# A two-block transformer layer: hits of the threshold search added on TensorE, bias rows made in the Fourier stage

## The chip, the cores and the metric

One core of a Trainium2 chip runs the whole program in one launch. The metric is the device time of one execution in microseconds. Before the change three runs took 3625.68, 3630.4 and 3633.86 us, a median of 3630.4 us.

## The reference: what is computed

Two blocks follow each other on 2048 tokens of 1024 channels, all in float32. The first block is a dilated window attention with a gated short convolution. The second block has three parts that matter here:

- The normalised and modulated input is projected to `u` (512 channels for the Fourier mix), `q` (8 heads of 64), `k` and `v` (2 heads of 64).
- The Fourier mix takes a two-dimensional Fourier transform of `u` over the 2048 tokens and, within each group of 64 channels, over the channels; its real part goes through a 64x64 matrix per group. Beside it runs a windowed attention whose logits get a learned bias: `rel_bias` is a table of 32 buckets by 8 heads, and the bias depends on the distance of key and query alone.
- An expert layer: each of 16 experts chooses the 256 tokens with the highest affinity to it (`aff`, the softmax of the router over the experts), runs them through two input matrices and one output matrix, and adds the weighted results back.

```python
aff = jax.nn.softmax(jnp.einsum('bsd,de->bse', h, w_router), axis=-1)
g, idx = lax.top_k(aff.transpose(0, 2, 1), cap)      # cap = 256 of 2048 tokens, for each of 16 experts
...
bias = rel_bias[t5_bucket(rel)]                       # by key position minus query position
```

## The kernel before

Tokens are cut into 16 tiles of 128 (`NT`), channels into chunks of 128 partitions (`P`). The program is a chain of stages, each a class with one method for each engine (`pe` TensorE, `act` ScalarE, `dve` VectorE, `pool` GpSimd, `sp` the queue that issues most DMAs). Every engine runs its own list in program order and waits on semaphores (`wait_ge`). At the end of a stage each engine waits for all semaphores of the stage (`all_done`), so no work of a stage starts before the one ahead is complete. There is no planner: `walk()` of a stage writes out the order, and each engine's method goes through that order, if nothing else is written there.

**MixIn** (lines 1409 to 1746) normalises the tokens tile by tile, transposes them (L1521) and projects them. For a tile `qkv` makes q, k and v in two banks; for every second tile `u` makes the four chunks of u for 256 tokens; `heads` transposes the normalised q and k (L1549, L1552). Float32 products are made of three products of split numbers (L171 to L173). Six PSUM banks are used in turn by `qkv`, `u`, `heads` and, once, at tile 8, by `rows`. ScalarE copies each chunk of u into one of two tiles (L1615) and waits, before it writes one again, for the landing of the store that last read it. SP issues the stores of v, u, q and k and the loads of the tiles ahead, all in one queue and in the order of `walk()`.

**The bias rows.** `FourierTables` holds the tables of the Fourier stage, loaded during MixIn (L1794), among them `hot` (33 x 512: for each of 512 relative positions the bucket as a one, with the sign turned, and a last row that marks positions outside the window) and `rb` (33 x 8: the bias table and a row of ones). `pe_rows` (L1799) multiplies them: 8 heads x 512 positions. `dve_rows` (L1803) copies the product over `hot`, and `sp_rows` (L1807) stores it to `s_bias` in memory as 8 x 128 x 512, each head's row 128 times, by one DMA with a broadcast source. In the Fourier stage `windows.sp_load` (L1840) reads it back with a step one element short of a row, so that partition i gets the row shifted by i. The windowed attention uses it after the Fourier stage.

**Fourier** (lines 1854 to 2082) works on four chunks of 128 channels of u. `fold` on VectorE (L2037 to L2039) adds and subtracts mirrored tokens into one pair of tiles `eo`, which must be free again before the next fold. TensorE multiplies the folded chunk with the channel matrices (L1956, four groups of four products, and one small product of a single token, L1960, called mid), ScalarE copies the result (L2017, L2020). `transform` on TensorE makes four products over the tokens in the order D, B, C, A (L1973) and a small one, `half` (L1980 to L1983), behind D; ScalarE copies D, half and B, VectorE adds up and writes the mixed rows (L2048 to L2062). All eight banks are used in turn; a bank is waited for until its last reader is done, and the mid product of fold c + 2 meets the bank of half of transform c, which VectorE frees with its last write of that transform. The order is fold 0, fold 1, transform 0, fold 2, transform 1, fold 3, transform 2, transform 3, on TensorE, ScalarE and VectorE alike. SP loads u chunk by chunk into two buffers, then the bias; the loads of chunks 2 and 3 wait until the fold that used the buffer is done. POOL's own queue loads k, v and the first q of the attention (`pool_load`).

**The threshold search** (`dve_search`, L2774 to L2803, and `Experts.pe`, L2616 to L2624) finds for each of the 16 experts the bit pattern of the 256th largest affinity, two bits in each of 15 rounds. `aff` lies as 128 partitions x 16 experts x 16 tiles. A round makes three candidates for each expert (`cand`), compares all 256 affinities of a partition with them (`hit`, 3 x 256 bf16), adds the 16 tiles of each expert up (`cnt`, 48 numbers), has TensorE add the partitions by a product with ones, tests whether the sums reach 256 (`step`) and puts the bits that hold into the threshold (`grow`, `thr`). Each step waits for the last. Behind the search VectorE works out the slots, picks the tokens of the first experts and splits their weights, and the experts begin.

Of the kernel before, what the change touches and what calls it, by code (L numbers as in the profile page):

```python
# [1408 lines left out]
class MixIn:  # L1409
# [3 lines left out]
    def __init__(self, core, wide, wide_in, tables):  # L1413
# [22 lines left out]
        for kind, t in self.walk():  # L1436
# [8 lines left out]
            elif kind == "rows":  # L1445
                self.use["rows", t] = len(self.free)
                self.free.append(("rows", 1))
# [24 lines left out]
    def walk(self):  # L1472

        yield "h", 0
        yield "weights", 0
        yield "h", 1
        for t in range(NT + 1):
            if 1 <= t < NT - 1:
                yield "h", t + 1
            if t == NT // 2:  # L1480
                yield "rows", 0
            if t < NT:
                yield "qkv", t
            if t % 2:
                yield "u", t // 2
            if t >= 1:
                yield "heads", t - 1
# [3 lines left out]
    def pe(self, w):  # L1491
        for kind, t in self.walk():
            if kind == "h":
                self.pe_to_h(w, t)
            elif kind == "rows":
                self.tables.pe_rows(w, self.pe_bank(w, "rows", t))
# [7 lines left out]
    def pe_bank(self, w, *use):  # L1504
        i = self.use[use]
        if i >= 6:
            kind, n = self.free[i - 6]
            w.wait_ge({"qn": self.qn_out, "u": self.u_out, "scaled": self.scaled, "rows": self.tables.rows_out}[kind], n)
# [119 lines left out]
    def dve(self, w):  # L1628
# [4 lines left out]
        for kind, t in self.walk():  # L1633
# [6 lines left out]
            elif kind == "rows":  # L1640
                self.tables.dve_rows(w, self.banks[self.use["rows", t] % 6])
# [61 lines left out]
    def sp(self, w):  # L1703
# [13 lines left out]
        for kind, t in self.walk():  # L1717
# [4 lines left out]
            elif kind == "rows":  # L1722
                self.tables.sp_rows(w)
# [25 lines left out]
class FourierTables:  # L1749
# [19 lines left out]
    def signals(self, s):  # L1769
        self.clear, self.loaded = s.take("f_clear", 2), s.dma("f_tables_in", 14)  # L1770
        self.rows_prod, self.rows_out, self.rows_st = s.take("rows_product", 1), s.take("rows_out", 1), s.dma("rows_stored", 1)
# [23 lines left out]

    def pe_rows(self, w, bank):

        w.wait_ge(self.loaded, 14)
        w.e.matmul(bank[0:NH2, :], self.rb, self.hot, start=True, stop=True).then_inc(self.rows_prod.h, 1)  # L1799

    def dve_rows(self, w, bank):
        w.wait_ge(self.rows_prod, 1)
        w.e.tensor_copy(self.hot[0:NH2, :], bank[0:NH2, :]).then_inc(self.rows_out.h, 1)  # L1803

    def sp_rows(self, w):
        w.wait_ge(self.rows_out, 1)
        w.e.dma_start(self.core.s_bias, self.hot[0:NH2, :].unsqueeze(1).broadcast_to([NH2, P, 4 * P])).then_inc(self.rows_st.h, 16)  # L1807
# [46 lines left out]
class Fourier:  # L1854
# [7 lines left out]
    def __init__(self, core, mixT, tables, windows):  # L1862
# [4 lines left out]
        NCH, NB = self.NCH, self.NB  # L1867
        self.cwt = [sb(f"f_cw{i}", [P, NCH, P]) for i in range(2)]
# [11 lines left out]
        for i in range(2):  # L1880
            self.use["cw", i] = len(self.free)
            n_act += 1
# [29 lines left out]

        self.u_in = [s.dma(f"f_u{i}_in", NCH // 2) for i in range(2)]
# [15 lines left out]
    def pe(self, w):  # L1929
        t = self.t  # L1930
        for i in range(2):
# [3 lines left out]
            end.then_inc(self.cw_prod.h, 1)  # L1935
        for kind, c in self.walk():
# [129 lines left out]
    def pool(self, w):  # L2066
        self.windows.pool_load(w)
# [436 lines left out]
class Experts:  # L2504
# [6 lines left out]
    ROUNDS = 15  # L2511
# [5 lines left out]
    def __init__(self, core):  # L2517
# [7 lines left out]
        self.hit, self.cnt = sb("hit", [P, 3, W], BF16), sb("cnt", [P, 3 * NE], BF16)  # L2525
# [43 lines left out]
        self.chosen = s.take("chosen", 2 + 7 * self.ROUNDS + 22)  # L2569
# [66 lines left out]
    def rounds_end(self):  # L2636
        return 2 + 7 * self.ROUNDS
# [136 lines left out]
    def dve_search(self, w):  # L2774
# [6 lines left out]
        for i in range(self.ROUNDS):  # L2781
            k = 2 + 7 * i
# [263 lines left out]
```

## Time and profile before

| | |
|---|---|
| median of three runs | 3630.4 us (3625.68 to 3633.86) |
| the profiled execution's own time | 3624.57 us |
| its span in the profile | 3622.8 us |
| mean granted TensorE clock | 0.958 |
| busy shares: TensorE, weight loads, VectorE, ScalarE, GpSimd | 91%, 77%, 50%, 37%, 27% |
| MixIn | to about 1827 us |
| Fourier stage | about 1827 to 1950 us |
| threshold search | 2391.9 to 2442.8 us |

All times in rows are microseconds from the start of the span, unless marked ns. PE is TensorE, PEld its weight loads, DVE VectorE, ACT ScalarE, POOL GpSimd, SP the DMA-issuing queue. L1549 is line 1549 of the kernel before. Matmuls are pipelined, so the lengths of neighbours overlap. A granted clock of 1.00 is 2.4 GHz, 0.50 is 1.2 GHz.

### The profile page before, as it was taken

The numbers are of one execution on the slowest core, as the hardware profiler recorded it, in microseconds if no ns is written. First come the engines' busy times: TensorE is split into PE (matmuls) and PEld (weight loads), VectorE is DVE, ScalarE is ACT, GpSimd is POOL, SyncE is SP. The second block draws the span as 40 slices with busy tenths as digits, with TensorE's granted clock in tenths as the row PEclk, the third lists the DMA queues.
The fourth block names the chain that finished last, engine by engine and source line by source line (L and its number), as shares of the span: only waits on it lengthen the run. The fifth ranks groups of instructions, "written<-read, shape, count | busy, mean of one in ns | idle before, by whom it ended". The sixth has DMA issues, their size and how long they took to land. (4 is left out here: it accounts for less than half of the span.)

```text
span 3622.8 us, 55365 instructions
## 1 busy us (share of the span) xinstructions
PE 3288.5 (91%) x21574; PEld 2771.6 (77%) x21575; DVE 1800.6 (50%) x4063; ACT 1328.8 (37%) x2927; POOL 988.0 (27%) x997
## 2 busy tenths in 40 slices
PE   6999999898999979789878999937999999999997
PEld 5777777676777758688755677727999999999997
DVE  3332232312888868532225952256555555655553
ACT  4111421113888832243314842213333433333341
POOL 3246422562122104333201224411122122112221
PEclk9999999998999989899899999958999999999999
DMA  5324422343444356433230122215666666666663
GB/s 164 88 79 152 145 79 67 122 137 120 148 130 130 94 211 243 157 110 74 58 107 28 49 83 104 105 67 174 207 212 209 209 209 211 209 206 214 209 209 94
DMA packets 430571, 509.30 MB, mean 141 GB/s; under 512 B 32740, under 2 KB 355140, under 8 KB 428390
## 3 DMA queue, kind: packets, MB, share of 16 engines
q1 hardware_dynamic: 411254, 452.00, 38.9%
q0 software_dynamic: 12928, 52.43, 5.5%
q8 instruction: 172, 2.82, 0.3%
q10 hardware_dynamic: 6128, 1.32, 0.2%
q14 instruction: 89, 0.73, 0.1%
HBM read 404.39 MB, written 101.28 MB: 140 GB/s over the span
## 5 line engine op out<-in xcount | busy, mean ns | idle before, releaser
L171 PE MATMUL bank<-w_hi,hT_hi 128*128 128x512 f32 x768 | 313.0, 408 | 0.3 <-POOL hT_lo L645 0.3
L172 PE MATMUL bank<-w_lo,hT_hi 128*128 128x512 f32 x768 | 305.1, 397 | 0.0
L173 PE MATMUL bank<-w_hi,hT_lo 128*128 128x512 f32 x768 | 305.0, 397 | 0.0
L1010 ACT ACTIVATE probs<-scores,rows 128x256 f32<-128x256 f32 (+1 forms) x576 | 258.8, 451 | 71.2 <-DVE rows L1051 68.3
L2710 ACT ACTIVATE e_sil<-bank 128x256 f32<-128x256 f32 x128 | 49.1, 383 | 493.1 <-PE bank L173 493.1
L1051 DVE CUSTOM_DVE_ANT_0 scores<-bank,band 128x256 f32<-128x256 f32 (+1 forms) x576 | 177.0, 363 | 61.9 <-PE bank L949 61.5
L2757 DVE TENSOR_TENSOR e_hid<-e_sil,bank 128x256 f32<-128x256 f32 x128 | 53.4, 417 | 266.4 <-ACT e_sil L2710 266.4
L2930 POOL DMA_INDIRECT out<-e_y,idx x32 | 51.1, 1596 | 472.6 <-DVE e_y L2895 467.7
L171 PEld LDWEIGHTS bank<-w_hi,hT_hi 128*128 128x128 f32 x768 | 146.5, 191 | 38.1 <-issue 7.2
L173 PEld LDWEIGHTS bank<-w_hi,hT_lo 128*128 128x128 f32 x768 | 145.9, 190 | 34.4
L172 PEld LDWEIGHTS bank<-w_lo,hT_hi 128*128 128x128 f32 x768 | 146.4, 191 | 30.8
L2908 POOL CAST e_hh<-e_hid 128x256 fp32r<-128x256 f32 x128 | 53.5, 418 | 422.3 <-DVE e_hid L2757 422.2
L578 DVE TENSOR_TENSOR w_lo<-w_raw,w_hi 128x1024 fp32r<-128x1024 f32 x64 | 95.1, 1490 | 143.1 <-ACT w_hi L496 142.9
L779 POOL TENSOR_TENSOR w_ada<-w_ada,c_act 128x1024 f32<-128x1024 f32 x48 | 94.9, 1978 | 166.8 <-DMA b_ada<-in_b_ada 166.8
L977 PE MATMUL bank<-probsT,at_v 128*64 128x128 f32 x1800 | 135.6, 284 | 3.1 <-DMA at_v<-s_v 3.1
L960 PE MATMUL bank<-eye,probs 128*128 128x128 f32 x900 | 125.6, 277 | 1.8 <-ACT probsT L1023 1.3
L651 POOL TENSOR_TENSOR turned<-rotA,rotB 128x512 f32<-128x512 f32 x48 | 61.7, 1284 | 228.7 <-DVE rotB L588 228.7
L977 PEld LDWEIGHTS bank<-probsT,at_v 128*64 128x64 f32 x1800 | 100.6, 136 | 27.1 <-issue 23.8
L171 PE MATMUL bank<-e_xTh,e_w0h 128*128 128x256 f32 x416 | 118.6, 285 | 2.2 <-DVE e_xTl L2886 2.2
L172 PE MATMUL bank<-e_xTl,e_w0h 128*128 128x256 f32 x416 | 118.4, 285 | 0.0
L173 PE MATMUL bank<-e_xTh,e_w0l 128*128 128x256 f32 x416 | 118.4, 285 | 0.0
L172 PE MATMUL bank<-e_xTl,e_w1h 128*128 128x256 f32 x416 | 117.7, 283 | 0.0
(360 smaller groups left out, 10294.0 us busy)
## 6 DMA issues: line engine op xcount, KB each, us to landing
e_raw<-in_w_gate SPq DMA_DIRECT2D x64, 1024.0 KB, 5.2
e_raw<-in_w_up SPq DMA_DIRECT2D x64, 1024.0 KB, 5.8
e_raw<-in_w_down SPq DMA_DIRECT2D x64, 1024.0 KB, 5.3
w_raw<-in_w_in SPq DMA_DIRECT2D x48, 512.0 KB, 4.2
w_ada<-in_w_ada SPq DMA_DIRECT2D x48, 512.0 KB
s_o<-rows SPq DMA_DIRECT2D x288, 66.0 KB, 1.9
o_in<-s_o SPq DMA_DIRECT2D x48, 396.0 KB, 4.4
s_qkT<-qkT SPq DMA_DIRECT2D x48, 256.0 KB, 2.3
```

The costliest lines, as they stand in the source:

```text
L171: pe.matmul(out, left.hi, right.hi, start=start, stop=False)
L172: pe.matmul(out, left.hi, right.lo, start=False, stop=False)
L173: return pe.matmul(out, left.lo, right.hi, start=False, stop=stop)
L578: w.e.tensor_tensor(to.lo, self.raws[m % 4][:, :, :], to.hi.bitcast(F32), ALU.subtract).then_inc(self.w_lo.h, 1)
L651: w.e.tensor_tensor(self.turned[r % 2][:, :], ra[:, :], rb[:, :], ALU.add).then_inc(self.rope_out.h, 1)
L779: w.e.tensor_tensor(wb[:, :, :], wb[:, :, :], self.ca[:, :].unsqueeze(2).broadcast_to([P, ND, ADA_CHUNK]), ALU.mult).then_inc(done.h, 1)
L960: end = w.e.transpose(bank[:, (2 * h + kb) * P:(2 * h + kb + 1) * P], pr[:, h, kb * P:(kb + 1) * P], self.core.eye[:, :])
L977: end = w.e.matmul(self.o_bank[own, cols], v[:, blk, own], pT[:, h, kb, :], start=kb == kb0, stop=kb == 1)
L1010: end = w.e.activation(pr[:, h, lo:], sc[:, h, lo:], ACT.Exp, bias=row[:, P + h:P + h + 1], scale=-1.0, accum_out=row[:, P + 2 + h:P + 3 + h])
L1051: end = w.e.tensor_tensor_reduce(sc[:, h, lo:], banks[h][:, lo:2 * P], self.band[:, lo:], 1.0, 3e38, ALU.add, ALU.min, row[:, P + h:P + h ...
L2757: w.e.tensor_tensor(self.hid[i % 2][:, :], self.sil[i % 2][:, :], self.bank("hidden", x, fh)[:, CAP:2 * CAP], ALU.mult).then_inc(self.mult ...
L2908: w.e.tensor_copy(self.h.hi[:, fh, :], self.hid[i % 2][:, :]).then_inc(self.h_hi.h, 1)
```

## The change

The bias rows leave MixIn, with their bank, and are made at the start of the Fourier stage: `rb` is copied 128 times side by side, so that one product for each head gives the head's row on all 128 partitions; four buffers `rows` take the products in turn, and eight plain stores of 128 x 512 write them. The loads on SP and POOL are put in another order, and VectorE gets an order of its own, in which a fold stands one place earlier.

```diff
 class MixIn:
-            if t == NT // 2:
-                yield "rows", 0
...
 class Fourier:
+        for h in range(NH2):
+            self.use["row", h] = len(self.free)
+            n_act += 1
+            self.free.append(("act", n_act))
...
     def pe(self, w):
+        w.wait_ge(self.rb_out, 1)
+        for h in range(NH2):
+            bank = self.pe_bank(w, "row", h)
+            w.e.matmul(bank[:, :], self.rb[:, h, :], t.hot, start=True, stop=True).then_inc(self.row_prod.h, 1)
...
     def act(self, w):
+        for h in range(NH2):
+            w.wait_ge(self.row_prod, h + 1)
+            w.wait_ge(self.row_st[h % 4], h // 4)
+            w.e.activation(self.rows[h % 4][:, :], self.banks[self.use["row", h] % 8][:, :], ACT.Copy).then_inc(self.act_out.h, 1)
...
     def dve(self, w):
         w.e.memset(self.eo[1][:, 0, 0:1], 0.0)
-        for kind, c in self.walk():
-            if kind == "fold":
-                self.dve_fold(w, c)
-            else:
-                self.dve_transform(w, c)
+        w.e.tensor_copy(self.rb[:, :, :], self.t.rb.unsqueeze(2).broadcast_to([N_BUCKETS + 1, NH2, P])).then_inc(self.rb_out.h, 1)
+        self.dve_fold(w, 0)
+        self.dve_fold(w, 1)
+        for c in range(self.NCH):
+            if c + 2 < self.NCH:
+                self.dve_fold(w, c + 2)
+            self.dve_transform(w, c)
...
     def pool(self, w):
+        w.wait_ge(self.folded, 2)
         self.windows.pool_load(w)
...
     def sp(self, w):
         self.sp_u(w, 0)
         self.sp_u(w, 1)
-        self.windows.sp_load(w)
+        for h in range(NH2):
+            w.wait_ge(self.act_out, 2 + h + 1)
+            w.e.dma_start(self.core.s_bias[h], self.rows[h % 4][:, :]).then_inc(self.row_st[h % 4].h, 16)
         for c in range(2, self.NCH):
             self.sp_u(w, c)
+        for st in self.row_st:
+            w.wait_ge(st, st.count)
+        self.windows.sp_load(w)
```

In the search the hits are laid out tile by tile (128 x 16 tiles x 3 candidates x 16 experts), the comparison is made in two halves of eight tiles, and sixteen products with ones, one for each tile, add up in one bank; the first eight wait for the first half only. `cnt` and its reduction are gone. The three tests of an expert are added by one reduction instead of two additions.

```diff
 class Experts:
     def pe(self, w):
         for i in range(self.ROUNDS):
-            w.wait_ge(self.chosen, 2 + 7 * i + 3)
-            w.e.matmul(bank[:, 0:3 * NE], self.ones[:, :], self.cnt[:, :], start=True, stop=True).then_inc(self.counted.h, 1)
+            for t in range(NT):
+                w.wait_ge(self.chosen, 2 + self.STEPS * i + (2 if t < NT // 2 else 3))
+                end = w.e.matmul(bank[:, 0:3 * NE], self.ones[:, :], self.hit[:, t, :, :].rearrange("p c e -> p (c e)"),
+                                 start=t == 0, stop=t == NT - 1)
+            end.then_inc(self.counted.h, 1)
...
     def dve_search(self, w):
-            e.tensor_tensor(self.hit[:, :, :].rearrange("p c (e t) -> p c e t", e=NE),
-                            aff[:, :, :].unsqueeze(1).broadcast_to([P, 3, NE, NT]),
-                            self.cand[:, :, :].bitcast(F32).unsqueeze(3).broadcast_to([P, 3, NE, NT]), ALU.is_ge).then_inc(done.h, 1)
-            w.wait_ge(done, k + 2)
-                e.tensor_reduce(self.cnt[:, :], self.hit[:, :, :].rearrange("p c (e t) -> p (c e) t", e=NE), AX.X,
-                                ALU.add).then_inc(done.h, 1)
+            for h in range(2):
+                n, ts = NT // 2, slice(h * NT // 2, (h + 1) * NT // 2)
+                e.tensor_tensor(self.hit[:, ts, :, :],
+                                aff[:, :, ts].rearrange("p e t -> p t e").unsqueeze(2).broadcast_to([P, n, 3, NE]),
+                                self.cand[:, :, :].bitcast(F32).unsqueeze(1).broadcast_to([P, n, 3, NE]), ALU.is_ge).then_inc(done.h, 1)
...
-            e.tensor_tensor(self.step[:, 0, :], self.step[:, 0, :], self.step[:, 1, :], ALU.add).then_inc(done.h, 1)
-            w.wait_ge(done, k + 5)
-            e.tensor_tensor(self.grow[:, :], self.step[:, 0, :], self.step[:, 2, :], ALU.add).then_inc(done.h, 1)
+                e.tensor_reduce(self.grow[:, :], self.step[:, :, :].rearrange("p c e -> p e c"), AX.X, ALU.add).then_inc(done.h, 1)
```

## Rows read from the trace of the kernel before

**Rows 1.** The page, part 1: busy us, share of the span, instructions.
```profile
PE 3288.5 (91%) x21574; PEld 2771.6 (77%) x21575; DVE 1800.6 (50%) x4063; ACT 1328.8 (37%) x2927; POOL 988.0 (27%) x997
```

**Rows 2.** Chain of waits, in the search: start us, us, what.
```profile
2436.31 0.97 DVE hit L2786
```

**Rows 3.** Timeline, SP, MixIn: start us, us, engine, line, operation, tiles, count [idle <-releaser].
```profile
1683.57 0.81 SPq L1807 DMA_DIRECT2D s_bias<-wide_more  x1
1687.35 12.02 SPq L1726 DMA_DIRECT2D s_v<-v_out  x1
```

**Rows 4.** Timeline, TensorE, MixIn: the transposes of the heads (L1549) of four tiles.
```profile
1675.22 0.60 PE L1549 MATMUL bank<-eye,qn 128*128 128x128 f32 x4
...
1731.86 1.12 PE L1549 MATMUL bank<-eye,qn 128*128 128x128 f32 x4 [14.49 <-ACT u_out L1615]
...
1760.70 0.60 PE L1549 MATMUL bank<-eye,qn 128*128 128x128 f32 x4
...
1791.75 0.60 PE L1549 MATMUL bank<-eye,qn 128*128 128x128 f32 x4
```

**Rows 5.** Waits, 1700 to 1745 us: who <- whom: us in total, times, longest.
```profile
ACT u_out L1615 <- DMA s_uT<-u_out: 29.1, 1, 29.1
```

**Rows 6.** Timeline, TensorE and VectorE, Fourier stage.
```profile
1827.65 3.54 PE L1934 MATMUL bank<-wide_more 128*128 128x128 f32 x16 [4.50 <-DMA s_kT<-tT]
...
1837.20 3.75 PE L1956 MATMUL bank<-f_cw,f_e 128*128 128x128 f32 x16 [6.01 <-DVE f_e L2039]
...
1845.58 2.05 PE L1956 MATMUL bank<-f_cw,f_e 128*128 128x128 f32 x16 [2.41 <-DVE f_e L2039]
...
1849.65 3.70 PE L1973 MATMUL bank<-wide,f_to 128*128 128x512 f32 x8
...
1867.20 0.75 DVE L2052 SCALAR_TENSOR_TENSOR f_ab<-bank,wide_more,f_b 128x512 f32<-128x512 f32 x1 [3.40 <-PE bank L1973]
...
1871.41 0.68 DVE L2037 TENSOR_TENSOR f_e<-f_u 128x511 f32<-128x511 f32 x1
...
1874.02 3.78 PE L1956 MATMUL bank<-f_cw,f_e 128*128 128x128 f32 x16 [6.93 <-DVE f_e L2039]
...
1880.27 3.70 PE L1973 MATMUL bank<-wide,f_to 128*128 128x512 f32 x8
...
1910.94 3.70 PE L1973 MATMUL bank<-wide,f_to 128*128 128x512 f32 x8
```

**Rows 7.** Timeline, VectorE and TensorE, one round of the search.
```profile
2395.57 0.21 DVE L2783 TENSOR_TENSOR cand<-thr,bits 128x48 int32<-128x48 int32 x1
2395.81 0.96 DVE L2786 TENSOR_TENSOR hit<-aff,cand 128x768 bf16<-128x768 f32 x1
2396.81 0.95 DVE L2791 TENSOR_REDUCE cnt<-hit 128x48 bf16<-128x768 bf16 x1
...
2397.82 0.22 PE L2620 MATMUL bank<-cnt,ones 128*128 128x48 bf16 x1 [3.15 <-DVE cnt L2791]
2398.08 0.21 DVE L2794 TENSOR_SCALAR step<-bank 128x48 f32<-128x48 f32 x1 [0.32 <-PE bank L2620]
...
2398.95 0.21 DVE L2783 TENSOR_TENSOR cand<-thr,bits 128x48 int32<-128x48 int32 x1
```

**Rows 8.** Groups by form, VectorE: busy us, mean ns of one | idle before.
```profile
L2823 DVE TENSOR_TENSOR rest<-aff,vals 128x256 f32<-128x256 f32 x1 | 0.4, 441 | 0.0
...
L2843 DVE TENSOR_TENSOR slot<-slot,cgt 128x256 f32<-128x256 f32 x1 | 0.4, 424 | 0.0
```

**Rows 9.** DMA issues, 1820 to 1860 us: KB each, median us to landing.
```profile
s_qT<-tT SPq DMA_DIRECT2D x2, 256.0 KB, 2.4
```

**Rows 10.** Timeline, TensorE, behind the search: bf16 products.
```profile
2444.64 0.63 PE L2624 MATMUL bank<-gteq_b,before 128*128 128x512 bf16 x1 [2.72 <-DVE slots L2819]
...
2454.12 0.32 PE L2654 MATMUL bank<-vals,hots 128*128 128x5 bf16 x4 [8.85 <-DVE hots L2858]
```

**Rows 11.** Windows: stretch, length, busy of PE, PEld, DVE, ACT, POOL, PEclk, DMA, GB/s.
```profile
2455.00:2460.00 5.00, 2.18 (x23) 1.44 (x22) 4.62 (x16) 0.00 (x0) 1.49 (x1) 0.50 0.01 2
```

More of the change, by code:

```diff
@@ L1444, in __init__ @@
                     self.free.append(("qn", t + 1))
-            elif kind == "rows":
-                self.use["rows", t] = len(self.free)
-                self.free.append(("rows", 1))
             elif kind == "u":
@@ L1507, in pe_bank @@
             kind, n = self.free[i - 6]
-            w.wait_ge({"qn": self.qn_out, "u": self.u_out, "scaled": self.scaled, "rows": self.tables.rows_out}[kind], n)
+            w.wait_ge({"qn": self.qn_out, "u": self.u_out, "scaled": self.scaled}[kind], n)
             if kind == "qn":
@@ L1639, in dve @@
                 self.dve_to_h(w, t)
-            elif kind == "rows":
-                self.tables.dve_rows(w, self.banks[self.use["rows", t] % 6])
             elif kind == "qkv":
@@ L1721, in sp @@
                     self.tables.sp_load(w)
-            elif kind == "rows":
-                self.tables.sp_rows(w)
             elif kind == "qkv":
@@ L1794, in sp_load @@
             w.e.dma_start(self.dft[i], io["t_dft"][i].rearrange("(t p) k -> p t k", p=P)).then_inc(done.h, 16)
[L1796 to L1807, printed above, removed]
 class Windows:
@@ L1867, in __init__ @@
         NCH, NB = self.NCH, self.NB
+        self.rb = sb("w_rb_all", [N_BUCKETS + 1, NH2, P])
+        self.rows = [sb(f"w_row{i}", [P, 4 * P]) for i in range(4)]
         self.cwt = [sb(f"f_cw{i}", [P, NCH, P]) for i in range(2)]
@@ L1911, in __init__ @@
                 self.dve_at[c] = n_dve
+        self.rb_out, self.row_prod = s.take("rb_all_out", 1), s.take("row_product", NH2)
+        self.row_st = [s.dma(f"row{i}_stored", NH2 // 4) for i in range(4)]
         self.u_in = [s.dma(f"f_u{i}_in", NCH // 2) for i in range(2)]
@@ L2510 @@
     FQ = NF // NQ
-    ROUNDS = 15
+    ROUNDS, STEPS = 15, 6
     W = NE * NT
@@ L2524, in __init__ @@
         self.step, self.grow = sb("step", [P, 3, NE]), sb("gain", [P, NE], I32)
-        self.hit, self.cnt = sb("hit", [P, 3, W], BF16), sb("cnt", [P, 3 * NE], BF16)
+        self.hit = sb("hit", [P, NT, 3, NE], BF16)
         self.ones = sb("ones", [P, P], BF16)
@@ L2568, in __init__ @@
         self.small_in, self.g2_in = s.dma("h_small_in", 4), s.dma("g2_in", 1)
-        self.chosen = s.take("chosen", 2 + 7 * self.ROUNDS + 22)
+        self.chosen = s.take("chosen", self.rounds_end() + 22)
         self.counted, self.ranked = s.take("counted", self.ROUNDS), s.take("ranked", 1)
@@ L2636, in rounds_end @@
     def rounds_end(self):
-        return 2 + 7 * self.ROUNDS
+        return 2 + self.STEPS * self.ROUNDS
     def bank(self, *use):
@@ L2785, in dve_search @@
             w.wait_ge(done, k + 1)
-            e.tensor_tensor(self.hit[:, :, :].rearrange("p c (e t) -> p c e t", e=NE),
-                            aff[:, :, :].unsqueeze(1).broadcast_to([P, 3, NE, NT]),
-                            self.cand[:, :, :].bitcast(F32).unsqueeze(3).broadcast_to([P, 3, NE, NT]), ALU.is_ge).then_inc(done.h, 1)
-            w.wait_ge(done, k + 2)
-            with self.core.nc.allow_low_precision(reason="counts up to 16"):
-                e.tensor_reduce(self.cnt[:, :], self.hit[:, :, :].rearrange("p c (e t) -> p (c e) t", e=NE), AX.X,
-                                ALU.add).then_inc(done.h, 1)
+            for h in range(2):
[3 more added lines that the diff above has]
+                                self.cand[:, :, :].bitcast(F32).unsqueeze(1).broadcast_to([P, n, 3, NE]), ALU.is_ge).then_inc(done.h, 1)
             w.wait_ge(self.counted, i + 1)
@@ L2796, in dve_search @@
             w.wait_ge(done, k + 4)
-            e.tensor_tensor(self.step[:, 0, :], self.step[:, 0, :], self.step[:, 1, :], ALU.add).then_inc(done.h, 1)
+            with self.core.nc.allow_low_precision(reason="up to three times one power of two"):
+                e.tensor_reduce(self.grow[:, :], self.step[:, :, :].rearrange("p c e -> p e c"), AX.X, ALU.add).then_inc(done.h, 1)
             w.wait_ge(done, k + 5)
-            e.tensor_tensor(self.grow[:, :], self.step[:, 0, :], self.step[:, 2, :], ALU.add).then_inc(done.h, 1)
+            e.tensor_tensor(self.thr[:, :], self.thr[:, :], self.grow[:, :], ALU.bitwise_or).then_inc(done.h, 1)
             w.wait_ge(done, k + 6)
-            e.tensor_tensor(self.thr[:, :], self.thr[:, :], self.grow[:, :], ALU.bitwise_or).then_inc(done.h, 1)
-            w.wait_ge(done, k + 7)
     def dve_slots(self, w):
```

5 lines of the change are left out of this document (1 added, 4 removed).

## The prediction

> **What bounds the kernel now.** I read the page's busy shares first: TensorE is busy 91% of the span [rows 1], so only stretches in which it stands still, or works at the lower clock, can give much. The chain of waits runs back from the end no farther than the last writes of the Fourier mix; one of its links is the search's comparison [rows 2]. What lies ahead of that I read from the timelines of the queues and engines, and there the diff touches three places where TensorE waits.
>
> The first is the input projection (MixIn). At 1683.57 SP issues the broadcast store of the bias rows, and the very next issue of that queue takes 12.02 us, against 0.81 for the store's own [rows 3]. The order of the rows shows the price: TensorE's transposes of the heads (L1549) come every 31.05 us for two tiles when nothing disturbs (1760.70 to 1791.75), but need 85.48 us for four tiles around the store, with an idle stretch of 14.49 us in it [rows 4]. TensorE waited for ScalarE's copy of u, and that waited 29.1 us for the landing of an earlier store of u [rows 5], which stood in the same queue behind the broadcast.
>
> The second is the Fourier mix. Each transform on TensorE is followed by 6.93 us of waiting for VectorE's fold, which VectorE only starts (1871.41) when it has finished the transform's last sums (from 1867.20) [rows 6]. The third is the threshold search: one strict chain per round, 3.38 us from candidate to candidate, in which TensorE gives 0.22 us [rows 7].
>
> **The change part by part.**
>
> *Bias rows leave MixIn.* Gone are one product, one copy, one broadcast store and the product's use of a bank. Four tiles would take 2 x 31.05 = 62.10 us; they took 85.48. The difference, 23.4 us, holds the idle stretches, the product itself and the work done at the lower clock after the stall. TensorE is gapless from there to the end of the stage, so I take all 23.4 us. Below, the 14.49 us alone; above, nothing beyond 23.4.
>
> *Bias rows enter the Fourier stage.* VectorE makes one broadcast copy (33 x 1024) ahead of the first fold, TensorE eight products of 128x512 after the two channel products, ScalarE eight evictions, SP eight stores of 256 KB, and two more loads of u queue on SP behind those stores. The channel products end at 1827.65 + 3.54 = 1831.2 [rows 6]. A group of four f32 products of 512 columns takes 3.70 us at the full clock (eight instructions, row of 1849.65), so eight take about 7.2: TensorE is free for the first fold at 1838.4, where before it began at 1837.20 after 6.01 us of waiting. VectorE's copy (1.2 us by the slope of [rows 8], worked out below) is over before the channel products are, and the load of u with it. The first fold is then done at the full clock instead of the lower: 4.07 us as the second one (1845.58 to 1849.65). Fold 0's products end at 1842.2, VectorE folds again in 2.6 (1871.41 to 1874.02), the second fold on TensorE takes 4.07: the first transform begins at 1848.9 instead of 1849.65, a gain of 0.8 us. If the new products ran at the lower clock it would be 7 us later; if they cost nothing, 2 us earlier. The stores: a plain store of the same 256 KB lands in 2.4 us [rows 9]; the four row buffers hold ScalarE back by no more than that, while the fold's evictions are not due before 1839. The loads of u for folds 2 and 3 move behind stores issued by about 1840, and were held until the first fold is done at 1842 anyway. The windows' loads move too: q, k and v on POOL's queue behind the second fold, the bias on SP behind everything. Their reader starts some 80 us later, so I cost that at nothing; without this cover it would be one load's landing.
>
> *Folds ahead of transforms on VectorE.* The diff also reorders VectorE: fold 2 now stands before transform 0, fold 3 before transform 1. Before, transforms 0, 1 and 2 begin at 1849.65, 1880.27 and 1910.94 [rows 6], 30.65 us apart. After: a transform occupies TensorE for 17.5 us (its last product frees VectorE at 1867.20); the fold is ready, so its products follow at the full clock in about 3.8 us. Its last small product needs the bank that the transform's half product held, free when VectorE ends the transform, 4.2 us after TensorE (1867.20 to 1871.41); with 0.4 us for that product the next transform begins 22.1 us after the last. Twice 8.55 makes 17.1 us. Late next is that bank. Bounds: 18 us if the bank doesn't gate; nothing if the fold is late again.
>
> *The search.* Removed per round: the reduction of the hits (0.95 us, with 1.00 from its start to the product's weights) and one of three small additions (0.21). Added: fifteen products and a split comparison. From [rows 7] and [rows 8]: a comparison costs 1.04 ns per element (768 in 958 ns and 256 in 424 ns), so 384 cost 0.56 us; the second half starts 0.48 after the first, since operations with no wait between them overlap by 0.08 (four of 0.68 and a short one fill 2.6 us in the fold). The spacing of the products is not in the trace. Four bf16 products of 5 columns at the lower clock take 0.32 us, one by itself 0.17 to 0.22: 0.03 to 0.05 us apart; 48 columns add at most 43 x 0.88 ns = 0.04, the slope between 0.63 us for 512 columns and 0.22 for 48 [rows 7, 10]. So 0.05 to 0.09; with no overlap at all, weights 0.10 plus product 0.22, 0.32. I take 0.07. I count on the lower clock, 0.50 or 1.2 GHz, which is granted before, during and after the search, in the stretch of the picks too [rows 11]. Then, from the first half's start: first eight products from 0.61, ninth at 1.17 (the second half is ready at 1.09), sixteenth at 1.66, and 0.27 later the counts are read (2397.82 to 2398.08 and a little), 1.93. Round: 0.24 + 1.93 + 0.24 + 0.24 + 0.21 = 2.86 against 3.38, 0.52 us less, 7.8 us in fifteen rounds. At 0.05 it is 11 us, at 0.09 it is 3; at the full clock with 0.03, 13. Everything after the search, weight loads included, hangs on its end, so this passes to the end of the kernel.
>
> The search reads the affinities with a step of 64 bytes from element to element. The row nearest to that: an operation whose second input steps 10 bytes takes 441 ns where its like takes 424 [rows 8], 17 ns for 256 elements, so some 0.03 us for a half, which I leave out of the sum. Larger steps on long operands have no row; a second cycle for every element is the other end, and a rival below. The Trainium skill (Advanced Engine Details and Errata, SBUF Cachelines) says that memory is read in lines of 16 bytes, that a line must be hit at least twice to hide its latency, and that an access which changes the line each time pays. The 17 ns hardly bear it out, and no row here has a step of 64 bytes; by the row the sum is the one below, by the rule that of rival 1.
>
> **Sum.** 23.4 + 0.8 + 17.1 + 7.8 = 49.1 us off the profiled execution's own 3624.57 us (span 3622.8), so 3575.5. The median of the runs is 3630.4, 5.8 above that execution; from it the forecast is 3581.3.
>
> **Rivals.**
> 1. *Each strided element costs a second cycle.* A half then takes 0.56 + 0.40 = 0.96 us, the second half ends 1.84 after the first began, the sixteenth product comes at 2.37, the round takes 3.57: 2.9 us lost instead of 7.8 gained: 3592. For it: no row has a step so large on long operands. Against: the 17 ns. This is what the skill's rule above would do.
> 2. *The clock rises within the rounds,* or products come 0.03 apart: 13 us in the search: 3576. Against: the clock of [rows 11].
> 3. *The folds are still late:* the stores of bias rows back up SP's queue as the broadcast did, u arrives late, and VectorE, in order, holds transform 0 behind fold 2. Most of the 17.1 goes: 3598. For it: 2 MB are stored as before. Against: 2.4 us for such a store.
> 4. *Slower: the products of one bank run one after another,* each waiting for the last one's end. The other parts give 41.3, so the search must lose 2.75 us a round; that decides from 0.29 us a product. At 0.32 the round is 6.6 us, 48 us lost: 3637. Against: the four products into two banks in 0.32 us.
> 5. *The change doesn't do what it says:* the stall of MixIn has another cause and stays: 3605. Against: it begins with the issue after the broadcast.
>
> **How the numbers follow.** Forecast 0.47, rival 1 0.30, rival 2 0.10, rival 3 0.07, rival 4 0.02, rival 5 0.02; 0.02 for mixtures. The range 3571 to 3597 takes in the forecast, rivals 1 and 2 and a spread of 5 us at their ends. A measurement of this kernel can tell about 0.2%, 7 us, from no change; only rival 4 and part of the mixtures come so near or above: faster 0.96, same 0.02, slower 0.02.
>
> **What would show it.** In the changed trace: no SP issue of over 5 us around tile 8, and L1549's successor every 31 us for two tiles without an exception; transforms 0, 1, 2 beginning 22 us apart, with VectorE's fold over before the transform's end; the bias load landed long before the windowed attention; the first fold on TensorE right behind the eighth row product; rounds of 2.86 us, comparison halves of 0.56 us, products 0.07 us apart. Halves of 0.96 us show rival 1, transforms still 30 us apart rival 3. The forecast is wrong if one of the two large terms, 23.4 or 17.1, is missing.

## The result, and the profile after

The changed kernel takes 3598.48 us (median of four runs, 3597.66 to 3599.89) against 3631.81 for the kernel before (four runs): a ratio of 0.9908, 95% interval 0.9893 to 0.9924, or 33 us less. The forecast was 3581.3, with a range of 3571 to 3597. So the sign was right, two thirds of the gain came, and the time lies 1.5 us outside the range. A second set of four runs on another occasion gave 3598.06 and 0.9914 (0.9896 to 0.9933).

Both profiles, cut at the same instructions, give this account (us; "first stages" is all that lies ahead of MixIn's first transpose, and the change doesn't touch it):

| stretch | before | after | difference | forecast |
|---|---|---|---|---|
| first stages | 1531.7 | 1541.7 | +10.0 | 0 |
| MixIn | 295.9 | 272.5 | -23.4 | -23.4 |
| Fourier, start to first transform | 22.0 | 30.4 | +8.4 | -0.8 |
| first transform to third | 61.3 | 44.4 | -16.9 | -17.1 |
| third transform to the attention | 39.9 | 39.9 | 0 | 0 |
| attention to the search | 441.3 | 443.0 | +1.7 | 0 |
| search | 50.7 | 45.6 | -5.1 | -7.8 |
| rest | 1179.9 | 1180.5 | +0.6 | 0 |

The first row is no effect of the change. In the profiles of the eleven experiments below, whose first stages are those of before, this stretch takes 1535.2 to 1540.4 us; the changed kernel itself took 1535.2 in its second profile. Of the thirteen profiled executions that of before is the shortest there, as its 3624.57 us against the median said, and the first one of the changed kernel the longest. The attention spreads likewise: 443.0 us in one profile of the changed kernel, 436.6 in the other.

The Fourier stage spreads too. In the second profile of the changed kernel the third, fourth and fifth line of the table would read 32.3, 46.1 and 41.6 us, together 5.3 more than in the first one; the timelines below show where they come from.

The page's first part answers to [rows 1]:

```profile
PE 3313.4 (92%) x21814; PEld 2787.3 (77%) x21814; DVE 1787.2 (50%) x4048; ACT 1334.1 (37%) x2935; POOL 986.2 (27%) x997
```

TensorE is busy for 24.9 us more in a shorter span: about 14.0 are the row products, and the search's 240 small products keep it busy for some 12 us more than fifteen did. A higher busy share is no gain in itself.

MixIn went as forecast. These are TensorE's transposes of the heads in the timeline after (start us, us, engine, line, operation, tiles, count), which answer to [rows 4]:

```profile
1685.17 0.60 PE L1542 MATMUL bank<-eye,qn 128*128 128x128 f32 x4
...
1716.20 0.60 PE L1542 MATMUL bank<-eye,qn 128*128 128x128 f32 x4
```

They come 31.03 us apart for two tiles, also here, around tile 8. In the Fourier stage the timeline of TensorE reads (same columns, then idle time before and what ended it), to set beside [rows 6]:

```profile
1814.22 3.76 PE L1917 MATMUL bank<-wide_more 128*128 128x128 f32 x16 [4.56 <-DMA s_kT<-tT]
1817.91 14.02 PE L1923 MATMUL bank<-wide_more,w_rb_all 33*128 33x512 f32 x16
1831.86 3.78 PE L1944 MATMUL bank<-f_cw,f_e 128*128 128x128 f32 x16
...
1844.64 3.70 PE L1961 MATMUL bank<-wide,f_to 128*128 128x512 f32 x8
...
1866.53 0.38 PE L1948 MATMUL bank<-f_cw,f_u 128*1 128x128 f32 x2 [0.89 <-DVE mixT L2057]
1866.84 3.70 PE L1961 MATMUL bank<-wide,f_to 128*128 128x512 f32 x8
...
1889.03 3.70 PE L1961 MATMUL bank<-wide,f_to 128*128 128x512 f32 x8
```

The transforms are 22.20 and 22.19 us apart (forecast 22.1). But the eight row products take 14.02 us where 7.2 were counted, and the windows of the same profile (stretch, length, busy us of PE, PEld, DVE, ACT, POOL with the number of instructions in brackets, granted clock, DMA share, GB/s) show that TensorE is busy without a break and its clock is 0.50, or 1.2 GHz.

```profile
1818.00:1832.00 14.00, 14.00 (x17) 5.23 (x17) 2.56 (x5) 4.81 (x9) 0.00 (x0) 0.50 0.51 202
1832.00:1836.00 4.00, 4.00 (x19) 4.00 (x20) 0.00 (x0) 1.48 (x3) 0.00 (x0) 0.50 0.28 103
```

The second profile shows more of it. Its row products take 14.02 us as well, but then the second fold on TensorE, and one group of products in each of the second and third transform, are slow too:

```profile
1835.04 3.51 PE L1944 MATMUL bank<-f_cw,f_e 128*128 128x128 f32 x16 [2.41 <-DVE f_e L2034]
...
1868.39 5.40 PE L1961 MATMUL bank<-wide,f_te 128*128 128x512 f32 x8
...
1892.28 5.40 PE L1961 MATMUL bank<-wide,f_te 128*128 128x512 f32 x8
```

The granted clock is 0.50 from 1834.9 to 1838.0, and again in each of the two groups, which take 3.70 us elsewhere. That makes nearly all of the 5.3 us. Two kernels below with the same Fourier stage (`aff_packed` and `steps`) show the same: 32.2 and 32.3, 46.1 and 41.6 us. So three of four profiles have these slow places, and the first one of the changed kernel, on which the table rests, has not.

One round of the search, VectorE and then TensorE, beside [rows 7]:

```profile
2374.94 0.21 DVE L2787 TENSOR_TENSOR cand<-thr,bits 128x48 int32<-128x48 int32 x1
2375.18 1.51 DVE L2793 TENSOR_TENSOR hit<-aff,cand 128x384 bf16<-128x384 f32 x2
2377.28 0.21 DVE L2797 TENSOR_SCALAR step<-bank 128x48 f32<-128x48 f32 x1 [0.60 <-PE bank L2622]
...
2377.98 0.21 DVE L2787 TENSOR_TENSOR cand<-thr,bits 128x48 int32<-128x48 int32 x1
...
2376.03 0.50 PE L2622 MATMUL bank<-hit,ones 128*128 128x48 bf16 x8 [1.82 <-DVE hit L2793]
2376.74 0.50 PE L2622 MATMUL bank<-hit,ones 128*128 128x48 bf16 x8 [0.21 <-DVE hit L2793]
```

A round is 3.04 us, not 2.86. Eight products take 0.50, so they come 0.04 apart (0.50 less the 0.22 of one, over seven), less than the 0.07 taken. The two halves of the comparison take 1.51 together, where 1.04 were counted: the mean of the thirty is 0.797 us for one.

### The profile page after: what moved, and what is told of

The parts are those of the page before. It is cut to its first block, busy times and chain, and to the rows that moved or that the text cites. A ratio compares the mean times of both kernels' runs of the same rounds, so it can differ in the third digit from the quotient of the medians.

```text
span 3598.0 us, 55857 instructions
## 1 busy us (share of the span) xinstructions
PE 3313.4 (92%) x21814; PEld 2787.3 (77%) x21814; DVE 1787.2 (50%) x4048; ACT 1334.1 (37%) x2935; POOL 986.2 (27%) x997
## 4 chain that ended last, share of the span: by engine, by line
PE 74%; DVE 9%; issue 8%; POOL 4%; DMA 2%; ACT 2%; SPq 1%; ACTq 0%; POOLq 0%; DVEq 0%
PE bank L171 19%; PE bank L172 19%; PE bank L173 19%; PE bank L977 3%; PE bank L949 3%; PE bank L960 3%; POOL turned L651 2%; PE bank L1961 2%; DVE w_s L2260 2%; PE bank L985 1%; DVE w_s L2273 1%; POOL hT_lo L645 1%; PE bank L2388 1%; PE bank L2669 1%; DVE hit L2793 1%
## 5 line engine op out<-in xcount | busy, mean ns | idle before, releaser
L586 DVE TENSOR_TENSOR rotA<-bank,cos 128x512 f32<-128x512 f32 x48 | 33.2, 691 | 171.3 <-PE bank L173 171.3
```

## The experiments

**The three parts alone.** Three kernels, each the one before with one part of the change.

```diff
# rows_alone: bias rows as in the changed kernel; VectorE's order and the search as before
# order_alone: in Fourier.dve of the kernel before
-        for kind, c in self.walk():
...
+        self.dve_fold(w, 0)
+        self.dve_fold(w, 1)
+        for c in range(self.NCH):
+            if c + 2 < self.NCH:
+                self.dve_fold(w, c + 2)
+            self.dve_transform(w, c)
# search_alone: Experts.pe and dve_search of the changed kernel, all else before
```

> Only the bias rows are moved from MixIn to the Fourier stage; VectorE's order of folds and the search stay as before. Theory (three parts that add up): MixIn loses its stall, about 23 us less; the start of the Fourier stage grows by about 8 us, because the eight row products run at a granted clock of 0.50 and take 14 us; transforms stay 30.65 us apart; in all 14 to 15 us faster than before. Rival (the gain of the change comes from elsewhere, or the parts hang together): under 8 us or over 20 us faster. All the work ahead of MixIn is that of before: if the changed kernel's first 1500 us, which its profile shows 9 us longer, were an effect of the change, this run should show it too; if they only spread between executions, it need not.

> Only VectorE's order in the Fourier stage is that of the change: fold 2 ahead of transform 0, fold 3 ahead of transform 1. Theory: transforms 22.2 us apart instead of 30.65, 17 us faster than before, and the stall of MixIn stays at 14.5 us. Rival (fold 2 is held by its load of u, which stands in SP's queue behind the load of the bias): transforms 25 to 30 us apart, 3 to 10 us faster.

> Only the search is that of the change. Theory (the strided reading of the affinities takes 0.80 us a half, and the products come 0.04 us apart): rounds of 3.05 us, 5 us faster than before. Rival (what the prediction counted, halves of 0.56 us): rounds of 2.86 us, 7.8 us faster.

Measured against 3630.76 of the kernel before: 3615.53 (ratio 0.9963, 0.9949 to 0.9978), 3612.9 (0.9949, 0.9932 to 0.9965) and 3626.83 (0.9988, 0.9979 to 0.9998), that is 15.2, 17.9 and 3.9 us less. Each is near what its theory expected, though the last gain is barely clear of no change. MixIn took 271.0 us with the rows moved and 297.0 without; the transforms are 22.2 us apart in the second; the rounds are 3.04 us in the third. The three gains sum to 37.0, four more than the whole change gives. Most of the four is seen in the first of them: its row products took 10.64 us and not 14.02.

```profile
1814.16 10.64 PE L1923 MATMUL bank<-wide_more,w_rb_all 33*128 33x512 f32 x16
```

Its windows (columns as in the windows above) show a clock that rises behind the channel products, and falls again while TensorE multiplies without a break, to rise once more in the fold:

```profile
1811.00:1814.00 3.00, 3.00 (x16) 2.94 (x14) 0.16 (x1) 0.60 (x1) 0.00 (x0) 0.50 0.86 270
1815.00:1818.00 3.00, 3.00 (x8) 1.31 (x7) 1.01 (x2) 1.79 (x3) 0.00 (x0) 1.00 0.90 369
1819.00:1825.00 6.00, 6.00 (x8) 1.93 (x7) 0.55 (x2) 1.95 (x4) 0.00 (x0) 0.50 0.53 199
...
1829.00:1831.00 2.00, 1.69 (x15) 1.27 (x13) 0.51 (x1) 1.33 (x4) 0.00 (x0) 1.00 0.00 0
```

No wait of TensorE stands where the clock fell, between 1818 and 1819; the products themselves were suspect.

**Row products over 128 rows.**

```diff
-        self.hot, self.rb, self.alt = cut(4 * P, N_BUCKETS + 1), cut(NH2, N_BUCKETS + 1), cut(BANK, 1)
+        self.hot, self.rb, self.alt = cut(4 * P), cut(NH2), cut(BANK, 1)
...
-        w.e.memset(self.rb[N_BUCKETS:N_BUCKETS + 1, :], 1.0).then_inc(self.clear.h, 1)
+        w.e.memset(self.rb, 1.0).then_inc(self.clear.h, 1)
+        w.e.memset(self.hot, 0.0).then_inc(self.clear.h, 1)
...
-        self.rb = sb("w_rb_all", [N_BUCKETS + 1, NH2, P])
+        self.rb = sb("w_rb_all", [P, NH2, P])
```

> The changed kernel, but with the eight row products made over 128 rows in place of 33: the table of positions is padded with zeros, the table of weights with ones, so the results are the same. Theory (TensorE's clock stays at 0.50 through these products because only 33 rows are fed): the clock is 1.00 before the first of them is far, as it was 1.00 again at 1831 in the kernel before; they take 7.5 to 9 us in place of 14.0, the first fold runs at the full clock, the first transform starts 6 to 8 us sooner, and the kernel is 39 to 41 us faster than before. Rival (the clock stays low after the wait between the stages whatever is multiplied): 14 us, clock 0.50, and the time of the changed kernel, 33 us faster than before.

Measured: 3589.13 us, ratio 0.9886 (0.9869 to 0.9902), 41.6 us less than before. Timeline and windows:

```profile
1810.31 3.76 PE L1918 MATMUL bank<-wide_more 128*128 128x128 f32 x16 [4.55 <-DMA s_kT<-tT]
1813.86 7.62 PE L1924 MATMUL bank<-wide_more,w_rb_all 128*128 128x512 f32 x16
1821.31 1.95 PE L1945 MATMUL bank<-f_cw,f_e 128*128 128x128 f32 x16
...
1827.77 2.97 PE L1945 MATMUL bank<-f_cw,f_e 128*128 128x128 f32 x16 [2.41 <-DVE f_e L2035]
...
1833.47 3.70 PE L1962 MATMUL bank<-wide,f_to 128*128 128x512 f32 x8
```

```profile
1815.00:1820.00 5.00, 5.00 (x12) 2.14 (x12) 2.56 (x5) 2.93 (x5) 0.00 (x0) 1.00 0.86 338
...
1829.00:1832.00 3.00, 3.00 (x16) 3.00 (x15) 0.00 (x0) 1.20 (x2) 2.62 (x4) 0.50 0.87 281
```

The same eight products, with zeros for the missing rows, take 7.62 us, and the clock is 1.00 from 1815.0 on, 1.1 us after they began. (In the two last kernels below, which have 128 rows too, the eight take 8.2 and 8.5 us in two pieces.) The first fold on TensorE begins 11.0 us into the stage; the prediction had 10.7 (3.54 and 7.2). The rival fell. The first transform is at 23.2 and not at 21.2, since the clock was at 0.50 once more in the second fold, behind the wait of 2.41 us, and that fold took 5.7 us to the transform's start in place of 4.1. Why the clock depends on the rows that are fed stays open.

**What makes MixIn's stall.** The prediction said that the broadcast store backs up SP's queue. Two kernels, both the one before with the store issued elsewhere:

```diff
# store_later: MixIn.sp doesn't issue it, Fourier.sp does
         self.sp_u(w, 0)
         self.sp_u(w, 1)
-        self.windows.sp_load(w)
+        self.t.sp_rows(w)
         for c in range(2, self.NCH):
             self.sp_u(w, c)
+        w.wait_ge(self.t.rows_st, 1)
+        self.windows.sp_load(w)
# store_act: MixIn.sp doesn't issue it, MixIn.act does, at the same place of walk()
+            elif kind == "rows":
+                self.tables.sp_rows(w)
```

> The kernel before with one thing moved: the broadcast store of the bias rows is issued by SP in the Fourier stage, behind the loads of the first two chunks of u, and not at tile 8 of MixIn; the product and its copy stay in MixIn, and the load of the bias waits for the store. Theory (the store alone, by backing up SP's queue, makes MixIn's stall): MixIn is 22 to 25 us shorter, as in the changed kernel, the Fourier stage stays as before, because the load of u behind the store isn't due for 20 us, and the kernel is 22 to 25 us faster than before. Rival 1 (the product, its bank or its copy make the stall): MixIn as long as before. Rival 2 (the store costs its time wherever it is issued): the stall moves to the Fourier stage, fold 2 waits for its chunk of u, and the kernel is under 10 us faster.

> The kernel before with the broadcast store of the bias rows issued at tile 8 as before, but by ScalarE on its own queue and not by SP. Nothing else is moved. Theory (the store hurts because the other stores of MixIn stand behind it in SP's queue): the idle stretch of 14.5 us on TensorE goes, SP has no issue of 12 us, MixIn is 20 to 25 us shorter, and the kernel 18 to 25 us faster than before. Rival (the store's packets hold the DMA engines themselves, whichever queue they come from): the stores of u still land some 29 us late, MixIn stays as long as before, no change.

The first: 3614.5 us, ratio 0.9962 (0.9948 to 0.9976), 15.9 less. MixIn takes 272.0 us, so the store alone makes the stall. But about 7.1 us of it come back in the Fourier stage, between rival 2 and the theory: the issues of the two next loads of u take 11.43 us from 1822.77 on, VectorE waits for the first of them, and TensorE for VectorE, as the timelines of SP, VectorE and TensorE show.

```profile
1809.02 0.81 SPq L1804 DMA_DIRECT2D s_bias<-wide_more  x1
1822.77 11.43 SPq L2082 DMA_DIRECT2D f_u<-s_uT  x2
...
1860.25 0.69 DVE L2035 TENSOR_TENSOR f_e<-f_u 128x511 f32<-128x511 f32 x1 [7.55 <-DMA f_u<-s_uT]
...
1862.87 3.64 PE L1954 MATMUL bank<-f_cw,f_e 128*128 128x128 f32 x16 [14.57 <-DVE f_e L2037]
```

The second: 3628.37 us, ratio 0.9989 (0.9978 to 0.9999), 2.4 less. The store stands in ScalarE's queue, yet SP's issues behind it still take 3.7 to 6.0 us each. SP's timeline:

```profile
1697.53 4.51 SPq L1736 DMA_DIRECT2D s_qT<-tT  x1
1702.09 4.61 SPq L1738 DMA_DIRECT2D s_kT<-tT  x1
...
1715.15 23.89 SPq L1731 DMA_DIRECT2D s_uT<-u_out  x4
```

MixIn takes 293.3 us, and ScalarE still waits for a store of u, nearly as long as in [rows 5] (who, whom, us in total, times, longest):

```profile
ACT u_out L1617 <- DMA s_uT<-u_out: 26.2, 1, 26.2
```

And a window beside the store, in this kernel and then in the kernel before (columns as in the windows above):

```profile
1710.00:1720.00 10.00, 10.00 (x80) 9.66 (x79) 2.97 (x9) 0.39 (x1) 1.15 (x1) 1.00 0.63 100
```

```profile
1700.00:1710.00 10.00, 10.00 (x83) 9.77 (x83) 2.31 (x7) 0.38 (x1) 1.80 (x1) 1.00 0.53 68
```

The order in SP's queue isn't the cause, then: SP's transfers beside the store are slow though it stands in another queue, as the rival expected. That the store holds the DMA engines themselves is the reading that fits. In the kernel before the DMA share in four such windows beside it is 0.48 to 0.57 at 53 to 99 GB/s. The Trainium skill (DMA: Bandwidth & Descriptors, Rules for kernel authors) says that an outermost dimension of fewer than 16 keeps a transfer on at most that many engines, and that other queues don't help because all run on the same sixteen. The store's outermost dimension is 8, half of sixteen; both statements agree with these rows, the share near one half and the 2.4 us that the other queue gave, though no view here shows single engines, and a store that differs from this one in its outermost dimension alone was not run.

**The step of 64 bytes.**

```diff
# aff_packed: the changed kernel, dve_search
+        e.tensor_copy(self.aff_t[:, :, :], aff[:, :, :].rearrange("p e t -> p t e")).then_inc(done.h, 1)
...
-                                aff[:, :, ts].rearrange("p e t -> p t e").unsqueeze(2).broadcast_to([P, n, 3, NE]),
+                                self.aff_t[:, ts, :].unsqueeze(2).broadcast_to([P, n, 3, NE]),
# steps: the changed kernel with ten comparisons of zeros x ahead of the search, st = 1, 1, 2, 2, 4, ... 16 elements
+            e.tensor_tensor(self.hit[:, 0:n, :, :],
+                            x[:, 0:n * NE * st].rearrange("p (t e s) -> p t e s", t=n, e=NE)[:, :, :, 0].unsqueeze(2)...
```

> The changed kernel with one more copy ahead of the search, which lays the affinities out tile by tile, so that both halves of the comparison read them element after element, in place of a step of 64 bytes. Theory (the step makes a half 0.80 us in place of 0.56): halves of 0.56 us, the second 0.48 after the first, rounds of 2.57 us in place of 3.04, the copy about 0.5 us once; 6.5 us faster than the changed kernel, 39 to 40 us faster than before. Rival (it is the split of the broadcasts into three levels, or the layout of the candidates, that costs): halves stay at 0.80 us and rounds at 3.04.

> The changed kernel with ten more comparisons ahead of the search, two each at steps of 4, 8, 16, 32 and 64 bytes, on zeros, each of 384 elements in the form of a half and each waiting for the last; they only measure and add some 9 us. Theory (every element that isn't beside the last costs more): 0.56 us at 4 bytes, more at once at 8, and 0.80 from there or from a somewhat larger step on. By the rule of memory lines (the Trainium skill, Advanced Engine Details and Errata, SBUF Cachelines) 4 and 8 bytes cost 0.56 us, 16 and up more. Rival (a second cycle for each strided element, as the prediction's rival had it): 0.96 us. All ten at 0.56: then it isn't the step, but what the affinities' tile is.

The first: 3592.69 us, ratio 0.9897 (0.9879 to 0.9915), 37.7 less than before where 39 to 40 were expected; rounds of 2.56 us and this comparison, both halves in 1.03:

```profile
2373.96 1.03 DVE L2795 TENSOR_TENSOR hit<-aff_t,cand 128x384 bf16<-128x384 f32 x2
```

Behind its copy of 0.26 us the search takes 38.4 us, 7.2 less than in the changed kernel. The second was run once, only to be measured in its profile (3609.66 us). Its windows of two comparisons each (stretch, length, DVE busy, clock, DMA share, GB/s), at 4, 8, 16, 32 and 64 bytes, read:

```profile
2371.94:2373.12 1.18, 1.12 (x2) 0.50 1.09 383
2373.12:2374.31 1.19, 1.12 (x2) 0.50 1.08 348
2374.31:2376.08 1.77, 1.70 (x2) 0.50 1.10 352
2376.08:2377.83 1.75, 1.68 (x2) 0.50 1.09 348
2377.83:2379.50 1.67, 1.62 (x2) 0.50 0.94 299
```

One comparison takes 0.56 us at 4 and 8 bytes, 0.84 to 0.85 at 16 and 32, 0.81 at 64. So the theory that a step costs at once at 8 bytes fell. The step costs at 16 bytes and more; where between 8 and 16 the cost sets in was not tried. In the changed kernel it is (0.80 - 0.56) / 384 = 0.63 ns for each element, not the second cycle of rival 1 (0.96 us a half). The rule weighed in the prediction (the Trainium skill, Advanced Engine Details and Errata, SBUF Cachelines: lines of 16 bytes, at least two hits on each) agrees with every one of the five.

**A better version.** It joins the 128 rows and the packed affinities, and divides the row products: five behind the channel products, three between the first two folds, where TensorE waited 2.41 us.

```diff
+    def row_part(self, c):
+        return range(0, 5) if c == 0 else range(5, NH2) if c == 1 else range(0)
...
         for kind, c in self.walk():
             if kind == "fold":
+                for h in self.row_part(c):
+                    bank = self.pe_bank(w, "row", h)
+                    w.e.matmul(bank[:, :], self.rb[:, h, :], t.hot, start=True, stop=True).then_inc(self.row_prod.h, 1)
```

> The changed kernel with 128 rows in the row products, the affinities laid out tile by tile, and the row products divided: five behind the channel products, three between the first and the second fold, where TensorE waits 2.4 us for VectorE. Theory (the misses of the prediction add up): first transform 18.8 us after the channel products begin, in place of 23.2 in the run with 128 rows alone, rounds of 2.57 us; 11 us faster than that run, 52 to 54 us faster than before. Rival (the clock falls again between the folds, or the stores delay the load of u): no better than 23 us, 47 to 48 us faster than before.

3582.09 us (3570.96 to 3587.46), ratio 0.9865 (0.984 to 0.989): 48.3 us less than before, and its interval lies below that of the changed kernel, though not below that of the kernel with 128 rows alone. The theory's 52 to 54 us weren't reached. The time is the one that the rival named, but not for its reasons: the first transform begins 19.66 us into the stage (18.8 expected). What was lost lies behind it: three of the four transforms now have one group of 5.40 us where others have 3.70, and stand 23.9 apart:

```profile
1829.95 3.70 PE L1966 MATMUL bank<-wide,f_to 128*128 128x512 f32 x8
...
1835.57 5.40 PE L1966 MATMUL bank<-wide,f_te 128*128 128x512 f32 x8
```

```profile
1836.00:1839.00 3.00, 3.00 (x5) 1.29 (x4) 0.00 (x0) 0.00 (x0) 0.00 (x0) 0.51 0.99 352
```

The second fence is the window in the slow group: a clock of 0.51, with TensorE busy throughout. Ahead of it stand seventeen products of one column, `half`. So these were divided:

```diff
# best_half, pe_transform: behind D only the eight products of `to`, and behind C
+            if name == "C":
+                w.wait_ge(self.act_out, self.act_at["half", c])
+                bank = self.banks[self.use["half", c] % 8]
+                for n in range(NB):
+                    w.e.matmul(bank[:, 0:1], te[:, n, :], t.altc, start=n == 0, stop=False)
...
```

> The version with the divided row products of 128 rows and the affinities laid out tile by tile, and one more change: the seventeen products of one column in a transform are no longer made in one piece behind the first group, but eight there and nine behind the third group. In the profile of that version the granted clock fell to 0.50 behind the seventeen, and the next group took 5.40 us in place of 3.70, in three of four transforms. Theory (the clock falls because of the seventeen small products in a row): no group of 5.40 us, transforms 22.2 us apart in place of 23.9, 5 us faster than that profile showed, 3574 to 3577 us. Rival (the clock falls for another reason, the divided products only move it): groups of over 5 us remain, and the time is about 3582 us.

Beside it the changed kernel was run once more, without an edit:

> The changed kernel once more, beside the two others. If its first 1320 us are some 5 to 9 us longer than those of the profile before because executions spread, they come out between 1313 and 1323 us; if the change makes them longer, at 1323 again. Either way its median should be 32 to 34 us below that of before.

3580.35 us, ratio 0.9864 (0.9843 to 0.9886), the same as without it. Groups of 5.40 us remain, now behind the nine:

```profile
1844.35 5.40 PE L1966 MATMUL bank<-wide,f_te 128*128 128x512 f32 x8
```

The theory of the seventeen fell. That products of one column bring the fall about is not shown and not excluded: here too it comes right behind them. The changed kernel, at 3598.06 us, spends 1535.2 us in its first stages, as the theory of a spread between executions had it. Its groups of 5.40, shown with the result, are missing in its first profile, so one kernel does it in some executions and not in others.

## Why the prediction was wrong

- *MixIn, -23.4: right in size* (-23.4, and 31.03 us for two tiles), and the store is its cause. That the two figures agree to the decimal is luck: with the store issued by SP in it MixIn took 295.9 to 297.1 us in three profiles, without it 271.0 to 273.7 in nine, so the term is 22 to 26 us. The mechanism was told wrongly: not the place in SP's queue but the store itself, as its move to another queue shows.
- *Fourier start, -0.8: the step that failed*, by 9.2 us. "Eight take about 7.2" and "the first fold is then done at the full clock" took the rate of [rows 6], 3.70 us for a group of 128 rows, for products of 33 rows. They took 14.02 us at a clock of 0.50, and with 128 rows 7.62. The prediction had the bound ("at the lower clock it would be 7 us later") and gave it no rival. By its own prices the slower search of rival 1 (3592) and these 7 us make 3599; the range to 3597 held each alone and not both. A second reading was wrong without a price: the load of u was not over before the channel products (VectorE waited for it until 1820.61, and they ended at 1817.9), but the row products covered that wait.
- *Order of the folds, -17.1: right* (-16.9 in the first profile), and with it the gate that was named, the bank freed by VectorE's last write: TensorE's wait ahead of the small product was 0.89 us.
- *Search, -7.8: mis-sized*, -5.1. Rival 1 had the cause, the step, but not the size: 0.80 us a half and not 0.96. The nearest row had a step of 10 bytes and showed 17 ns; `steps` shows no cost at 8 bytes and one at 16. The rule of the Trainium skill, set aside at that place, was the better guide. A round came out 0.18 us longer than forecast: the second half is ready 0.47 later (1.56 us after the first began, not 1.09), 0.08 of which the first eight products would have covered, and the products, 0.04 apart and not 0.07, gave back seven spacings, 0.21. Two instructions behind that row the trace of the kernel before had a warning that the prediction did not weigh, an operation of the same size whose output steps 10 bytes as well and which takes 867 ns in place of 424 (group by form, busy us, mean ns, idle before):

```profile
L2827 DVE TENSOR_TENSOR vals<-rest,vals 128x256 bf16<-128x256 f32 x1 | 0.9, 867 | 0.0
```

- *Rivals 2 to 5 didn't happen*: the clock stayed at 0.50 through the rounds and the products came 0.04 apart, the folds were in time, eight products of one bank took 0.50 us, and MixIn's stall went.
- *A clock taken for granted.* With the terms of the first profile the sum is 23.4 - 8.4 + 16.9 + 5.1 = 37.0, so 3593.8 from 3630.8. That lies inside the range; the measured time is 4 to 5 us above it. The prediction also had the second fold "takes 4.07" and the transforms at the full clock throughout, and in three of four profiles the clock fell there again. With the terms of the second profile (MixIn 22.8, the Fourier rows -10.3, 15.2 and -1.7, the search 5.1) the gain is 31.1, so 3599.7. The measured 3598.1 and 3598.5 lie between the two sums. How many executions are of either kind isn't shown, and first stages and attention differ by some 6 us between the two profiles as well, so the last microseconds stay open.

## What to carry to other kernels

Read the granted clock of the stretch in which new products are put, and the rows that they feed, before they are priced with the rate of others. Where an operand is read with a new step, look on which side of a stated bound the nearest row lies; and where two doubtful terms can come together, let the range hold both. A transfer that stalls others is moved and reshaped: moving it alone gave 15.9 us of some 23, issuing it from another queue 2.4.

## What the hardware showed that was not expected

- TensorE's clock stayed at 0.50 (four profiles), or fell to it from 1.00 (one), while products of 33 rows kept the engine 100% busy; with the same products padded to 128 rows it rose to 1.00 behind their first 1.1 to 2.5 us (three profiles).
- It also fell to 0.50 in transforms, behind products of one column, in some executions and not in others: 1.7 us each, up to three in a stage. What decides it stays open.
- Two megabytes stored from 8 partitions made ScalarE wait 29.1 and 26.2 us for the landing of another store, from SP's queue and from ScalarE's; eight plain stores of the same two megabytes from 128 partitions made no engine wait in the changed kernel.
